# Up products of a PEER block in four column groups of one PSUM bank

## The edit

The four products of a tile write partitions 32b to 32b+31 of one bank instead of partitions 0 to 31 of four banks. The final norm's gain, the square, the scaling and the store are laid out likewise, on 128 partitions x 512 columns; the sum over the four column groups of a token is made by one small matmul. Only the last `up` tile is gathered in pieces. The host puts the output's columns back in order.

```diff
-QUARTERED = 2
+QUARTERED = 1
...
+B_SUM = 5
...
-    fg_rep = at("fg_rep", [OWN, D], F32, o_y_out)
-    out_sb = at("out_sb", [OWN, D], F32, o_mid)
-    assert o_pool - o_mid >= 4 * D
-    junk2 = at("junk2", [OWN, D], F32, o_xrep)
+    fg_rep = at("fg_rep", [P, COLS], F32, o_y_out)
+    out_sb = at("out_sb", [P, COLS], F32, o_mid)
+    junk2 = at("junk2", [P, COLS], F32, o_xrep)
...
-        for ready, cols in ((final_act, slice(0, D // 2)), (final, slice(D // 2, D))):
-            sp.wait_ge(ready, 2)
+        for ready, cols in ((final_act, slice(0, COLS // 2)), (final, slice(COLS // 2, COLS))):
+            sp.wait_ge(ready, 1)
             sp.dma_start(out_d[:, cols], out_sb[:, cols]).then_inc(s_out, 16)
...
         nc.scalar.activation(small[:, 17:18], ones[:, 0:1], ACT.Sqrt)
-        for b in range(4):
-            act.wait_ge(quarter_done, b + 1)
-            nc.scalar.activation(junk2[:, b * COLS:(b + 1) * COLS], ps[0:OWN, B_UP + b, :], ACT.Square,
-                                 accum_out=ssq4[:, b:b + 1]).then_inc(sq4, 1)
+        act.wait_ge(quarter_done, 4)
+        nc.scalar.activation(junk2[:], ps[:, B_UP, :], ACT.Square, accum_out=ssq4).then_inc(sq4, 1)
         act.wait_ge(var4, 1)
         nc.scalar.activation(rstd4, rstd4, ACT.Sqrt).then_inc(std4, 1)
         act.wait_ge(rs4, 1)
-        act.wait_ge(gained, 3)
-        for b in (0, 1):
-            part = out_sb[:, b * COLS:(b + 1) * COLS]
-            nc.scalar.activation(part, part, ACT.Copy, scale=rstd4).then_inc(final_act, 1)
+        act.wait_ge(gained, 1)
+        part = out_sb[:, 0:COLS // 2]
+        nc.scalar.activation(part, part, ACT.Copy, scale=rstd4).then_inc(final_act, 1)
...
-                m = matmul(ps[0:OWN, B_UP + b, :], spread[:, i % 2, :],
+                m = matmul(ps[b * OWN:(b + 1) * OWN, B_UP, :], spread[:, i % 2, :],
                            ring[up_load(i) % RING][:, b * COLS:(b + 1) * COLS], start=False, stop=(i == TILES - 1))
                 if i == TILES - 1:
                     m.then_inc(quarter_done, 1)
             if i < TILES - 1:
                 m.then_inc(up_used, 1)
+
+        pe.wait_ge(sq4, 1)
+        matmul(ps[:, B_SUM, 0:1], fold_rep[:].rearrange("p a t -> p (a t)"), ssq4, start=True,
+               stop=True).then_inc(sum4, 1)
...
-        dve.wait_ge(fg_kept, 4)
-        for b in range(3):
-            gain(b)
-        dve.wait_ge(sq4, 4)
-        v_.tensor_reduce(rstd4, ssq4, AX.X, ALU.add).then_inc(sum4, 1)
+        dve.wait_ge(fg_kept, 1)
+        dve.wait_ge(sq4, 1)
+        half = slice(0, COLS // 2)
+        v_.tensor_tensor(out_sb[:, half], ps[:, B_UP, half], fg_rep[:, half], ALU.mult).then_inc(gained, 1)
         dve.wait_ge(sum4, 1)
-        v_.tensor_scalar(rstd4, rstd4, 1.0 / D, RMS_EPS, ALU.mult, ALU.add).then_inc(var4, 1)
+        v_.tensor_scalar(rstd4, ps[:, B_SUM, 0:1], 1.0 / D, RMS_EPS, ALU.mult, ALU.add).then_inc(var4, 1)
         dve.wait_ge(std4, 1)
         v_.reciprocal(rstd4, rstd4).then_inc(rs4, 1)
         dve.wait_ge(rs4, 1)
-        cols = slice(3 * COLS, 4 * COLS)
-        v_.scalar_tensor_tensor(out=out_sb[:, cols], in0=ps[0:OWN, B_UP + 3, :], scalar=rstd4, in1=fg_rep[:, cols],
+        half = slice(COLS // 2, COLS)
+        v_.scalar_tensor_tensor(out=out_sb[:, half], in0=ps[:, B_UP, half], scalar=rstd4, in1=fg_rep[:, half],
                                 op0=ALU.mult, op1=ALU.mult).then_inc(final, 1)
-        dve.wait_ge(gained, 3)
-        part = out_sb[:, 2 * COLS:3 * COLS]
-        v_.tensor_scalar(part, part, rstd4, None, ALU.mult).then_inc(final, 1)
```

More of the change, by code:

```diff
@@ L172, in bass_hymba_peer_block @@
     fg = at("fg", [1, D], F32, o_grep)
-    fg_rep = at("fg_rep", [OWN, D], F32, o_y_out)
-    out_sb = at("out_sb", [OWN, D], F32, o_mid)
-    assert o_pool - o_mid >= 4 * D
-    junk2 = at("junk2", [OWN, D], F32, o_xrep)
+    fg_rep = at("fg_rep", [P, COLS], F32, o_y_out)
+    out_sb = at("out_sb", [P, COLS], F32, o_mid)
+    junk2 = at("junk2", [P, COLS], F32, o_xrep)
     rstd1, rstd3, ssq3 = small[:, 0:1], small[:, 1:2], small[:, 4:8]
     exp_sum, exp_rec, part_id = small[:, 8:9], small[:, 9:10], small[:, 10:11]
-    rstd4, ssq4 = small[0:OWN, 2:3], small[0:OWN, 12:16]
+    rstd4, ssq4 = small[:, 2:3], small[:, 12:13]
     std_ln, _ = place("std_ln", [P, OWN])
@@ L433, in _ @@
             if i == 3 * EARLY_TILES:
-                for b in range(4):
-                    act.wait_ge(fg_ready, b + 1)
-                    nc.scalar.activation(fg_rep[:, b * COLS:(b + 1) * COLS], ps[0:OWN, B_FINAL + b, :],
-                                         ACT.Copy).then_inc(fg_kept, 1)
+                act.wait_ge(fg_ready, 4)
+                nc.scalar.activation(fg_rep[:], ps[:, B_FINAL, :], ACT.Copy).then_inc(fg_kept, 1)
             act.wait_ge(hidden_ready, i + 1)
@@ L639, in _ @@
         for b in range(4):
-            matmul(ps[0:OWN, B_UP + b, :], ident[:, 0:OWN], h1[:, b * COLS:(b + 1) * COLS], start=True, stop=False)
+            matmul(ps[b * OWN:(b + 1) * OWN, B_UP, :], ident[:, 0:OWN], h1[:, b * COLS:(b + 1) * COLS], start=True, stop=False)
         for i in range(TILES):
@@ L646, in _ @@
                 for b in range(4):
-                    matmul(ps[0:OWN, B_FINAL + b, :], ones[0:1, 0:OWN], fg[:, b * COLS:(b + 1) * COLS], start=True,
+                    matmul(ps[b * OWN:(b + 1) * OWN, B_FINAL, :], ones[0:1, 0:OWN], fg[:, b * COLS:(b + 1) * COLS], start=True,
                            stop=True).then_inc(fg_ready, 1)
@@ L948 @@
     aps = [nc.dram_tensor(k, v.shape, mybir.dt.from_np(v.dtype), kind="ExternalInput").ap() for k, v in maps[0].items()]
-    out = nc.dram_tensor("out", (OWN, D), F32, kind="ExternalOutput").ap()
+    out = nc.dram_tensor("out", (P, COLS), F32, kind="ExternalOutput").ap()
     bass_hymba_peer_block(nc, *aps, out)
     r = run_bass_kernel_spmd(nc, maps, core_ids=list(range(CORES)))
-    return np.concatenate([r.results[core]["out"] for core in range(CORES)])[None]
+    out = [r.results[core]["out"].reshape(4, OWN, COLS).transpose(1, 0, 2).reshape(OWN, D) for core in range(CORES)]
+    return np.concatenate(out)[None]
```

## The program it belongs to

```python
h = h + peer_ffn(rms_norm(h, ffn_norm_g), ...)
h = rms_norm(h, final_norm_g)

def block(args):                       # per token: 8 heads x 16 experts
    u = jnp.take(down, ib, axis=0)
    hidden = jnp.einsum("rd,rhkd->rhk", xb, u)
    act = gb * jax.nn.gelu(hidden, approximate=False)
    v = jnp.take(up, ib, axis=0)
    return jnp.einsum("rhk,rhkd->rd", act, v)
```

## Where the time went without the edit

| | before |
|---|---|
| time, median of 3 runs | 411.11 us (410.73 to 411.4) |
| profiled execution: its time | 411.09 us |
| profiled execution: span of the slowest core | 408.7 us |
| spans of the 8 cores | 406.3 to 408.7 us |
| TensorE busy | 286.6 us (70%) |
| DMA, mean rate over the span | 326 GB/s |
| up products (L656), busy | 129.8 us in 256 records |
| idle before up products | 47.0 us, 40.0 of it ended by the gather of `up` |

### Profiler output for the unedited kernel

How to read it: one execution, slowest core, us unless ns; L and a number is a source line. 1 busy time by engine, 2 the same in 40 slices (tenths; PEclk the granted TensorE clock), 3 DMA queues, 4 the chain that set the end, 5 groups by cost and what they waited for, 6 DMA issues and landing times.

```text
span 408.7 us, 3236 instructions; the slowest of 8 cores (406.3 to 408.7 us)
## 1 busy us (share of the span) xinstructions
PE 286.6 (70%) x1010; PEld 85.3 (21%) x1010; DVE 138.6 (34%) x228; ACT 49.0 (12%) x111; POOL 96.3 (24%) x95
## 2 busy tenths in 40 slices
PE   0997666888586857595459399986756857847773
PEld 0332222254122111050033021221111111111110
DVE  4100906300000103025106772744344344344343
ACT  2022000111310122011001302000000000000014
POOL 0000000113000000002770283883452353470000
PEclk9999997998857686556557876998999899899899
DMA  7999999999999999999999999999999999999961
GB/s 220 324 348 341 343 344 343 340 341 324 327 350 342 344 342 343 337 342 332 338 347 337 338 346 343 350 326 323 342 348 334 344 346 344 349 313 333 344 247 28
DMA packets 18899, 133.28 MB, mean 326 GB/s; under 512 B 2178, under 2 KB 2306, under 8 KB 3010
## 3 DMA queue, kind: packets, MB, share of 16 engines
q0 software_dynamic: 9568, 67.11, 48.1%
q1 hardware_dynamic: 9316, 65.98, 47.8%
HBM read 132.83 MB, written 0.26 MB: 326 GB/s over the span
## 4 chain that ended last, share of the span: by engine, by line
DMA 40%; SPq 39%; PE 12%; DVE 3%; issue 3%; ACT 1%; ACTq 0%; DVEq 0%; POOL 0%; POOLq 0%
SPq L258 38%; DMA ring<-in_up,index 30%; DMA ring<-in_weights 10%; PE ps L656 9%; PE ps L647 1%; DVE ring L858 1%; PE ps L548 1%; SPq L266 1%; ACT L439 1%; SPq L264 1%; PE ps L474 0%; SPq L241 0%; ACT out_sb L453 0%; DVE match L832 0%; DVE match L829 0%
## 5 line engine op out<-in xcount | busy, mean ns | idle before, releaser
L656 PE MATMUL ps<-ring,spread 128*32 128x512 f32 x256 | 129.8, 660 | 47.0 <-DMA ring<-in_up,index 40.0
L858 DVE SCALAR_TENSOR_TENSOR ring<-ring,xrep 128x2048 f32<-128x2048 f32 x32 | 73.3, 2291 | 75.4 <-DMA ring<-in_down,index 75.2
L474 PE MATMUL ps<-ring,hg 128*64 128x512 f32 x192 | 50.4, 652 | 26.6 <-DMA ring<-in_weights 26.2
L321 POOL DMA_INDIRECT ring<-in_down,index x32 | 33.3, 1042 | 117.4 <-DVE index L837 94.6
L656 PEld LDWEIGHTS ps<-ring,spread 128*32 128x32 f32 x256 | 28.6, 119 | 148.8 <-issue 148.8
L321 POOL DMA_INDIRECT ring<-in_up,index x30 | 45.6, 1521 | 55.9 <-PE ps L656 37.7
L474 PE MATMUL ps<-ring,xg 128*32 128x512 f32 x128 | 29.4, 991 | 23.8 <-DMA ring<-in_weights 23.8
L474 PE MATMUL ps<-ring,mix 128*32 128x512 f32 x128 | 21.9, 765 | 11.6 <-DMA ring<-in_weights 11.6
L474 PEld LDWEIGHTS ps<-ring,hg 128*64 128x64 f32 x192 | 14.6, 147 | 55.8 <-issue 55.7
L439 ACT ACTIVATE gelu<-hidden 128x1 f32<-128x1 f32 x32 | 6.5, 202 | 153.7 <-DVE ring L858 153.7
L863 DVE TENSOR_SCALAR spread<-fold,gelu,gate 128x32 f32<-128x32 f32 x32 | 10.1, 315 | 38.4 <-ACT gelu L439 24.7
(11 more groups left out here) (128 smaller groups left out, 163.0 us busy)
## 6 DMA issues: line engine op xcount, KB each, us to landing
ring<-in_weights SPq DMA_DIRECT2D x60, 1024.0 KB, 33.6
pool_w<-in_pool_w SPq DMA_DIRECT2D x1, 1024.0 KB, 32.1
keys<-in_keys SPq DMA_DIRECT2D x1, 1024.0 KB, 34.5
ring<-in_up,index POOLq DMA_INDIRECT x38, 39.3
hT<-in_hT SPq DMA_DIRECT2D x1, 512.0 KB, 4.4
ring<-in_down,index POOLq DMA_INDIRECT x32, 38.5
out<-out_sb SPq DMA_DIRECT2D x2, 128.0 KB, 2.1
vec<-in_vec SPq DMA_DIRECT2D x1, 160.0 KB, 4.3
```

Of the source, the lines that this page charges most:

```text
L321: nc.gpsimd.indirect_dma_start(rows[:, :], None, up_d if is_up else down_d, bass.IndirectOffsetOnAxis(ap=index[:, i:i + 1], axis=0)).then_ ...
L474: m = matmul(ps[part:part + width, bank, :], stationary[:, k0 + k, :], ring[c % RING][:, k * COLS:(k + 1) * COLS], start=(r == 0 and k * w ...
L656: m = matmul(ps[0:OWN, B_UP + b, :], spread[:, i % 2, :], ring[up_load(i) % RING][:, b * COLS:(b + 1) * COLS], start=False, stop=(i == TIL ...
L858: v_.scalar_tensor_tensor(out=rows, in0=rows, scalar=1.0, in1=xrep[:], op0=ALU.mult, op1=ALU.mult, accum_out=hidden[:, i:i + 1]).then_inc( ...
```

## Measured

New time over old: 0.9941, so faster.

The changed kernel takes 408.70 us (median of 12 runs, 407.88 to 410.61) where the kernel before takes 411.06 us beside it: a ratio of 0.9941, 95% interval 0.9924 to 0.9958, or 2.4 us. Measured again on another chip it took 410.33 us beside 412.38, a ratio of 0.9933 (0.9909 to 0.9958). The profiled execution of the first measurement took 409.83 us, more than most, with a span of 408.1 us.

The account below looks back on a forecast made before the run. The prediction took gathers to bound the up phase and the last quarter of rows to set its end. From 411.1 it took 1.2 us for the sum and 0.3 for the closing: 409.6, or 409.4 with some chance of full clock; range 408.0 to 411.2.

Parts of the forecast that it names:

- The up phase itself gives nothing back: Up phase: gathers bind it, DMA 0.98 to 0.99 busy up to 395 us; faster products mostly lengthen the waits.
- Half clock, 1.9 us a tile: Up phase: TensorE, with less to do, probably falls to clock 0.50; a tile then costs at most 1.9 us.
- Overlap in column groups: Up products: four of a tile run in four column groups, as query products do: 8 records in 1.93 us.
- The rival: Tile 31: at half clock groups do not overlap behind staggered waits; 6.8 us, kernel 412.5; any slower result given 0.07.
- The last quarter of rows sets the end: End of up phase: the last quarter of gathered rows sets the end, last landing put at 399.6 us.
- The end of the sum, 1.2 us earlier: After the last landing: sum complete at 401.3 us instead of 402.5, or 400.6 at full clock, 1.9 less.
- The closing, 0.2 to 0.3 us shorter: Chain after the sum: square stays 0.7 us, fold costs more, scaling and gain less; 0.2 to 0.3 us shorter.
- The fold on TensorE: Closing: replaces the 0.16 us reduce; with weight load and semaphores about 0.6 us more.
- The scaling: Closing: scaling and gain, 1.33 us in two pieces, fall to about 0.5, one 128x256 piece per engine.
- The sum: Whole kernel: 411.1 - 1.2 - 0.3 = 409.6 us; 409.4 with some chance of full clock.
- a chance of full clock: Last product: about 0.86 us at full clock against 1.8 at half; some chance of it moves 409.6 to 409.4.

## Looking back

### Why the prediction was right, and which steps were off

The forecast was 409.4 us with a range of 408.0 to 411.2 and faster at 0.74; the kernel took 408.70, ratio 0.9941 (0.9924 to 0.9958).

**The main cause of the gain is that the last two up tiles overlap their four products behind the last `down` tile.** With that overlap alone taken away (every product 128 columns wide, most of them zeros, all else as changed) the ratio to the kernel before was 1.002 instead of 0.994: the change would have gained nothing. The new closing still gave its 0.8 us there (420.32 us for 421.14 with the old one and serial products), but gathering the second-last tile (tile 30) whole cost the kernel before 1.8 us. From the start of the last dot to the start of the closing square, below the tail, this kernel needed 10.65 us on the mean of its cores, the changed one 7.4 to 7.7, the kernel before 8.46.

**The up phase itself gives nothing back: right.** The step was that the gathers bind it and shorter products only lengthen the waits. Busy time of the up products fell by 67.6 us and idle time before them rose by 72.3, with the DMA engines 0.99 busy. Kernels with TensorE at very different loads had the last dot start within 0.6 us of each other on one chip.

**Half clock, 1.9 us a tile: right.** The granted clock was 0.50 (1.2 GHz) from 380 to 395 us where it had been 0.90, and a tile took 1.93 us. What TensorE did before is what decides: with three extra products behind each tile, it was 1.00 (2.4 GHz) from 395 us on and a tile took 1.07 us. The Trainium skill, TensorE: Matmul & The Clock Gate, "What's actually happening", says that the throttled state is the default and activity releases it; the trace agrees by those two clocks.

**Overlap in column groups: right, also at half clock.** At full clock, a tile took 0.99 us from start to start in the kernel whose TensorE was kept busy with extra products, for 3.43 us (8 records of 0.43) without groups, a factor of 3.5. The Trainium skill, TensorEngine Tiling (Array Packing), "Theoretical Speedup", gives up to 4 for a dimension of at most 32; this run came close to it. The rival, that at half clock the groups would not overlap and the kernel end at 412.5, did not happen.

**The last quarter of rows sets the end: right.** On all 16 cores of the changed kernel's two profiles the last product started 0.13 to 0.14 us behind the last landing, so nothing that TensorE did earlier held it up. In the kernel before TensorE was still behind when the last piece landed: from the last landing to the complete sum it took 2.52 us there, and 1.99 and 1.78 in the changed kernel.

**The end of the sum, 1.2 us earlier: too much, since a term was left out.** The step took the last bytes that the DMA engines moved, 399.6, for the landing and added one product at half clock, 1.8 us (which gives 401.4; it says 401.3). On that core of the kernel before the landing was seen at 400.04, 0.4 us behind the last bytes; the product would start 0.13 us later and take 1.89 us. That gives 402.06, less than 0.5 us ahead of the 402.51 of the kernel before. Measured, the tail shrank by 0.73 and 1.05 us in two profiles, 0.53 and 0.74 of it behind the last landing. The rest, 0.2 and 0.3, is a landing that came sooner behind the dot, which varied from 4.95 to 6.22 us over the cores and is not shown to be the change's doing.

The step also put no price on gathering tile 30 whole. On the profiled core TensorE could begin tile 30 only 3.0 us behind the start of the last dot, not 0.9, but the last product was not held up by that. The price is paid in clock: with tile 30 in pieces too the tail was 6.87 us, and the last product took 1.13 us on the mean of the cores instead of 1.86 and 1.64, as the clock had then mostly risen to full. Without overlap the same single edit is paid for in waiting: in the kernel before it cost 1.8 us of time and 2.1 us of tail.

**The closing, 0.2 to 0.3 us shorter: the mis-sized term.** The changed closing alone, with the pace of the products and the gathers as before, gave 0.8 us, ratio 0.998 (0.9963 to 0.9997). The chain from square to store fell by 0.53 us, from 3.27 to 2.74. The fold on TensorE was priced, with no row behind it, at 0.6 us more than the reduce it replaces; it cost 0.24: on that kernel's core 0 from the square's end to the next step 0.59 us passed, where before it was 0.35. The fold's 0.35 us ran beside VectorE's 0.42 us gain of one half, so that its price was hidden; only where the clock was still at half did it show, 0.56 us, and the closing took 2.95 us there. The scaling, priced at about 0.5 us for 1.33, took 0.51.

**The sum.** The forecast was 1.2 + 0.3 plus 0.2 for a chance of full clock. Measured side by side: 0.8 us for the closing alone and another 1.2 us for the overlap with tile 30 whole, 2.05 us at the medians of that chip. That the second figure equals the forecast's 1.2 is partly luck: only 0.9 us of it is tail, and 0.3 is a shorter stretch of the store, which the forecast left as it was. What closing and store save beyond the chain's 0.53 us was not settled: the store's own stretch varied from 2.5 to 2.9 us among kernels with the same store code, and the profiles leave 0.3 to 0.7 us less outside the span in every kernel with the new closing, part of which may be a shifted start.

### What to carry to other kernels

When a phase is bound by its loads, cut the work behind the last load, and price it from the last landing on: here 67.6 us less product time were worth about 1.2 us. Count the landing from its semaphore and not from the last bytes moved; here 0.5 us lay between those bytes and the product that waited for them. Two edits of one change can pull against each other: with both last tiles in pieces, overlap took the tail from 8.30 to 6.87 us, and gathering the second-last tile whole took 0.5 to 0.9 of that back, so each is to be priced on the path of its own. An engine made faster in a phase of waiting may be granted a lower clock just when its last piece counts (1.89 us for that product instead of 1.02); look at the clock of the last stretch, not at the mean.

### What the runs showed of the hardware that was not expected

The wait for a gathered piece ended with the same lag everywhere: on 32 cores, in the four profiles of kernels with column groups, the product that waited for the last piece started 0.13 to 0.14 us behind the piece's semaphore event, and that event came 0.3 to 0.5 us behind the last bytes.

TensorE's clock differed from core to core in the same kernel, and the end with it. In the kernel without overlap two tiles took 8.80 us on core 7, behind a wait of 2.89 us (clock 0.65 over the first 4 us), and 7.10 us on core 1, behind one of 0.35 us (clock 1.00). The length of the wait just before does not tell it alone: in the kernel before with one tile in pieces, two tiles took 7.03 us behind a wait of 2.68 us on core 1 and 8.72 us behind one of 2.16 us on core 5. The tail of the kernel without overlap ran from 9.7 to 12.2 us over the cores, partly for this reason and partly because TensorE was still at the tile before; that of the changed kernel, with a clock of 0.50 in the up phase, only from 6.9 to 8.3 us in two profiles.

How far the chip's slowest core stands over the mean did not follow the change in the same way on each chip. In one set of runs it was 2.3 us in the kernel before, 2.2 without overlap and 1.2 with overlap and two tiles in pieces, so that about 1.1 us of that kernel's gain is there and not in the tail. In another set it was 1.6 us in the kernel before and with the closing alone, and 1.7 with the whole change.
